# Sharing the second expert table's rows between partitions: another partner in the first half, and a level in the second half, in an 8-core hybrid layer with product-key experts

## The edit

In the first half the partner is 16 partitions away (near, a matrix made from the identity), not 64; in the second half it is still the one 64 away. `to_near` and `to_opposite`, constants from the host, say who begins; they replace `choose_sides`, which worked out the like on VectorE. For the second half turns are replaced by a level: each partition's number of empty places over both halves, corrected by what was shared in the first, is summed by a matmul with `apart_engines` over a group of eight partitions (same bits 6 and 4 to 2 of the number), minus the same sum of the group 64 away. A sixteenth of that difference, with the partition's own share of places, sets how many of the rows in question one partner of the pair takes before the other takes the rest. The matrices are made on VectorE after the second half's choice of experts.

```diff
 SMALL: ... + ("turns", 4)
+        to_near, to_opposite, even_step = (turns[:, i:i + 1] for i in range(3))
+        near, apart_engines = q_sb[:, 0:P], q_sb[:, P:2 * P]
-        SIDE = col(24)
+        IDLE, IDLE_THEN, COME, GONE, MINE, LEVEL, BOTH, SIGN = (col(24 + i) for i in range(8))
...
-                def partners(g, values):
-                    return nc.tensor.matmul(ps[:, PARTNER_BANKS[g], 0:values.shape[-1]], partner, values, start=True, stop=True)
+                def partners(g, values, at=0):
+                    return nc.tensor.matmul(ps[:, PARTNER_BANKS[g], at:at + TOPK], (near, partner)[g], values,
+                                            start=True, stop=True)
                 def swap_unused(g):
                     pe.wait_ge(unused_known, g + 1)
+                    if g == 1:
+                        nc.tensor.matmul(ps[:, PARTNER_BANKS[g], TOPK:TOPK + 1], apart_engines, IDLE, start=True, stop=True)
                     partners(g, unused).then_inc(partner_known, 1)
                 def even_out(g):
...
-                    nc.tensor.matmul(ps[:, SPREAD_BANKS[g], :], partner, going.rearrange("p k t -> p (k t)"),
+                    nc.tensor.matmul(ps[:, SPREAD_BANKS[g], :], (near, partner)[g], going.rearrange("p k t -> p (k t)"),
...
-                def choose_sides():
...
+                def make_matrices():
+                    tens = lambda ap: ap.rearrange("p (h a l) -> p h a l", h=4, a=2)
+                    for a in range(2):
+                        nc.vector.tensor_copy(tens(near)[:, :, a, :], tens(ident)[:, :, 1 - a, :])
+                    thirty_two, sixteen = cand[:, 0:32], cand[:, 32:48].rearrange("p (s e) -> p s e", s=2)
+                    difference = cand[:, 48:64].rearrange("p (s e) -> p s e", s=2)
+                    chain(nc.vector.tensor_reduce(thirty_two, ident.rearrange("p (m b) -> p m b", b=4), AX_X, ALU.add))
+                    chain(nc.vector.tensor_reduce(sixteen, thirty_two.rearrange("p (s f e) -> p s e f", s=2, f=2), AX_X, ALU.add))
+                    for s in range(2):
+                        last = nc.vector.tensor_tensor(difference[:, s, :], sixteen[:, s, :], sixteen[:, 1 - s, :], ALU.subtract)
+                    chain(last)
+                    for s in range(2):
+                        last = nc.vector.tensor_copy(
+                            apart_engines.rearrange("p (s f e b) -> p s f e b", s=2, f=2, e=8)[:, s, :, :, :],
+                            difference[:, s, :].unsqueeze(1).unsqueeze(3).broadcast_to([P, 2, 8, 4]))
+                    last.then_inc(matrices, 1)
+                    nc.vector.tensor_scalar(SIGN, to_opposite, -2.0, 1.0, ALU.mult, ALU.add)
+                def take_turns():
+                    chain(nc.vector.tensor_scalar(flip, one_of_two, -2.0, 1.0, ALU.mult, ALU.add))
+                    chain(nc.vector.tensor_tensor_scan(turn, flip, one_of_two, 0.0, ALU.mult, ALU.add))
+                    chain(nc.vector.scalar_tensor_tensor(out=here, in0=turn, scalar=to_near, in1=one_of_two,
+                                                         op0=ALU.is_equal, op1=ALU.mult))
+                def take_up_to_level():
+                    nc.vector.scalar_tensor_tensor(out=flip, in0=unused, scalar=0.0, in1=one_of_two,
+                                                   op0=ALU.is_equal, op1=ALU.mult, accum_out=MINE)
+                    chain(nc.vector.tensor_tensor_scan(turn, ONES[:, 0:TOPK], one_of_two, 0.0, ALU.mult, ALU.add))
+                    nc.vector.scalar_tensor_tensor(out=BOTH, in0=turn[:, TOPK - 1:TOPK], scalar=to_opposite, in1=even_step,
+                                                   op0=ALU.mult, op1=ALU.add)
+                    chain(nc.vector.scalar_tensor_tensor(out=LEVEL, in0=ps[:, PARTNER_BANKS[1], TOPK:TOPK + 1], scalar=1.0 / 16,
+                                                         in1=MINE, op0=ALU.mult, op1=ALU.add))
+                    chain(nc.vector.scalar_tensor_tensor(out=LEVEL, in0=LEVEL, scalar=SIGN, in1=BOTH, op0=ALU.mult, op1=ALU.add))
+                    chain(nc.vector.tensor_scalar(flip, turn, LEVEL, None, ALU.is_lt))
+                    chain(nc.vector.scalar_tensor_tensor(out=here, in0=flip, scalar=to_opposite, in1=one_of_two,
+                                                         op0=ALU.not_equal, op1=ALU.mult))
                 def share_with_partner(g):
                     dve.wait_ge(partner_known, g + 2)
                     chain(nc.vector.tensor_tensor(one_of_two, ps[:, PARTNER_BANKS[g], 0:TOPK], unused, ALU.not_equal))
-                    chain(nc.vector.tensor_scalar(flip, one_of_two, -2.0, 1.0, ALU.mult, ALU.add))
-                    chain(nc.vector.tensor_tensor_scan(turn, flip, one_of_two, 0.0, ALU.mult, ALU.add))
-                    chain(nc.vector.scalar_tensor_tensor(out=here, in0=turn, scalar=SIDE, in1=one_of_two,
-                                                         op0=ALU.is_equal, op1=ALU.mult))
+                    (take_turns, take_up_to_level)[g]()
...
+                def idle_so_far():
+                    chain(nc.vector.tensor_tensor(GONE, GONE, COME, ALU.subtract))
+                    chain(nc.vector.scalar_tensor_tensor(out=IDLE_THEN, in0=IDLE_THEN, scalar=1.0 / (NK * NK), in1=GONE,
+                                                         op0=ALU.mult, op1=ALU.add))
                 def weigh(g):
...
-                    nc.vector.scalar_tensor_tensor(out=unused, in0=kept, scalar=0.0, in1=beyond[:, g, :],
-                                                   op0=ALU.is_equal, op1=ALU.mult).then_inc(unused_known, 1)
+                    if g == 0:
+                        nc.vector.scalar_tensor_tensor(out=unused, ..., accum_out=IDLE_THEN).then_inc(unused_known, 1)
+                    else:
+                        chain(nc.vector.scalar_tensor_tensor(out=unused, ..., accum_out=IDLE))
+                        nc.vector.scalar_tensor_tensor(out=IDLE, in0=IDLE, scalar=1.0 / (NK * NK), in1=IDLE_THEN,
+                                                       op0=ALU.mult, op1=ALU.add).then_inc(unused_known, 1)
...
-                choose_sides()
                 find_shares(0)
...
                 choose(1)
+                make_matrices()
...
                 for k in range(1, 9):
                     dot(1, k)
+                idle_so_far()
                 part_spread(0)
+    turns = [bit(4) ^ bit(0), bit(6) ^ bit(0), (4 * bit(5) + 2 * bit(1) + bit(0)) / 8 + 3 / 32, 0 * bit(0)]
```

More of the change, by code:

```diff
@@ L61 @@
 for _name, _n in (("g_mix", C), ("gate_w", C * 2 * NH), ("b_i", 1), ("b_f", 1), ("start", 1), ("causal", OWN),
+                  ("turns", 4),
                   ("same_token", P), ("taps", 3 * DC // P), ("g_ml", DM // P), ("keys", 2 * NK)):
@@ L95, in hybrid_layer @@
         g_ml = part("g_ml").rearrange("p (c h) -> p c h", h=NH)
+        turns = part("turns")
+        to_near, to_opposite, even_step = (turns[:, i:i + 1] for i in range(3))
         keys = part("keys").rearrange("p (s n) -> p s n", s=2)
@@ L212, in hybrid_layer @@
             sem("unused_known"), sem("partner_known"), sem("parted"), sem("evened"))
+        matrices, partners_of, level_known = sem("matrices"), sem("partners_of"), sem("level_known")
         y_sum_done, y_root_done, out_ready = (
@@ L553, in _ @@
                 pe.wait_ge(constants, 4)
-                partners(0, idx_f[:, :, :].rearrange("p g k -> p (g k)")).then_inc(partner_known, 1)
+                pe.wait_ge(matrices, 1)
+                nc.tensor.matmul(ps[:, PARTNER_BANKS[0], 0:TOPK], near, idx_f[:, 0, :], start=True, stop=True)
+                nc.tensor.matmul(ps[:, PARTNER_BANKS[0], TOPK:2 * TOPK], partner, idx_f[:, 1, :], start=True, stop=True)\
+                    .then_inc(partner_known, 1)
                 count_sharers(0, True, True)
@@ L994, in share_with_partner @@
                     chain(nc.vector.tensor_tensor(one_of_two, ps[:, PARTNER_BANKS[g], 0:TOPK], unused, ALU.not_equal))
-                    chain(nc.vector.tensor_scalar(flip, one_of_two, -2.0, 1.0, ALU.mult, ALU.add))
-                    chain(nc.vector.tensor_tensor_scan(turn, flip, one_of_two, 0.0, ALU.mult, ALU.add))
-                    chain(nc.vector.scalar_tensor_tensor(out=here, in0=turn, scalar=SIDE, in1=one_of_two,
-                                                         op0=ALU.is_equal, op1=ALU.mult))
-                    nc.vector.scalar_tensor_tensor(out=come, in0=unused, scalar=0.0, in1=here, op0=ALU.is_gt, op1=ALU.mult)
+                    (take_turns, take_up_to_level)[g]()
+                    nc.vector.scalar_tensor_tensor(out=come, in0=unused, scalar=0.0, in1=here, op0=ALU.is_gt, op1=ALU.mult,
+                                                   accum_out=COME)
                     chain(nc.vector.tensor_tensor(go, one_of_two, here, ALU.subtract))
                     nc.vector.tensor_tensor(come, come, to_partner[:, g, :], ALU.mult)
```

(16 more changed lines are left out.)

## The program it belongs to

```python
def peer_ffn(xn, w_query, sub_keys_1, sub_keys_2, expert_u, expert_v):
    ...
    idx = jnp.take_along_axis(i1, a, axis=-1) * N_KEYS + jnp.take_along_axis(i2, bsel, axis=-1)
    gate = jax.nn.softmax(sc.astype(jnp.float32), axis=-1).astype(xn.dtype)
    def block(args):
        xb, ib, gb = args
        u = jnp.take(expert_u, ib, axis=0)
        act = jax.nn.gelu(jnp.einsum('td,thkd->thk', xb, u), approximate=False)
        vv = jnp.take(expert_v, ib, axis=0)
        return jnp.einsum('thk,thkd->td', gb * act, vv)
```

## The kernel as it stood

| | before |
|---|---|
| time, median of 3 runs (range) | 472.15 us (470.47 to 473.21) |
| span of the profiled execution, slowest core (5) | 464.4 us |
| spans of the 8 cores | 461.6 to 464.4 us |
| mean granted TensorE clock, die 0 / die 1 | 0.715 / 0.726 |
| busy, core 5: PE / DVE / POOL / ACT | 61% / 34% / 15% / 12% |
| gathers of the two tables (software queue) | 56.86 MB, 36.2% of the DMA engines' span |
| all DMA traffic | 152.13 MB, mean 328 GB/s |

### One profiled run, no edit

How to read it: one execution, slowest core, us unless ns; L and a number is a source line. 1 busy time by engine, 2 the same in 40 slices (tenths; PEclk the granted TensorE clock), 3 DMA queues, 4 the chain that set the end, 5 groups by cost and what they waited for, 6 DMA issues and landing times.

```text
span 464.4 us, 4873 instructions; the slowest of 8 cores (461.6 to 464.4 us)
## 1 busy us (share of the span) xinstructions
PE 283.6 (61%) x1740; PEld 118.9 (26%) x1740; DVE 156.9 (34%) x339; ACT 57.7 (12%) x98; POOL 68.2 (15%) x76
## 2 busy tenths in 40 slices
PE   0499879656956566557547657324305476698674
PEld 0396344111822122101013225123102122132011
DVE  0323111000401000000020074779999899940001
ACT  3421210000001000200000003006022150001000
POOL 2100000000000000000000012334413243457100
PEclk9999899999975655565657567557655597979657
DMA  7999999999999999999999999999999999999991
GB/s 215 334 339 346 337 339 346 343 308 338 344 345 341 350 347 316 334 339 346 344 344 342 344 310 339 339 341 335 349 343 343 320 342 329 337 339 341 335 316 64
DMA packets 22639, 152.13 MB, mean 328 GB/s; under 512 B 3768, under 2 KB 4024, under 8 KB 4156
## 3 DMA queue, kind: packets, MB, share of 16 engines
q1 hardware_dynamic: 13104, 94.51, 60.2%
q0 software_dynamic: 9216, 56.86, 36.2%
q10 hardware_dynamic: 296, 0.45, 0.4%
HBM read 161.80 MB, written 0.26 MB: 349 GB/s over the span
## 4 chain that ended last, share of the span: by engine, by line
SPq 34%; DMA 23%; issue 14%; DVE 13%; PE 12%; ACT 1%; DVEq 1%; POOL 0%; POOLq 0%; ACTq 0%
SPq L261 34%; DMA ring<-weights 15%; DMA ring<-expert_v,v_idx 6%; DVE xnT L925 5%; PE ps L362 3%; DVE x_nat L933 3%; DMA x_nat<-x_window 2%; PE ps L327 2%; PE ps L577 2%; PE ps L352 1%; PE ps L479 1%; PE ps L525 1%; ACT x_nat L601 0%; PE ps L342 0%; PE ps L369 0%
## 5 line engine op out<-in xcount | busy, mean ns | idle before, releaser
L327 PE MATMUL ps<-ring,xnT 128*32 128x256 f32 (+1 forms) x512 | 67.3, 552 | 32.2 <-DMA ring<-weights 32.2
L925 DVE SCALAR_TENSOR_TENSOR xnT<-ring,ps 128x2048 f32<-128x2048 f32 x32 | 71.3, 2283 | 0.2 <-DVE x_nat L916 0.2
L299 POOL DMA_INDIRECT ring<-expert_u,idx x32 | 30.2, 943 | 208.7 <-DVE idx L885 151.7
L577 PE MATMUL ps<-ring,x_nat 128*32 128x512 f32 x256 | 40.8, 750 | 16.1 <-DMA ring<-expert_v,v_idx 15.1
L327 PEld LDWEIGHTS ps<-ring,xnT 128*32 128x32 f32 (+1 forms) x512 | 23.9, 139 | 75.3 <-issue 72.6
L455 PE MATMUL ps<-ring,mixT 128*32 128x512 f32 x128 | 29.1, 996 | 19.5 <-DMA ring<-weights 17.9
L308 POOL DMA_INDIRECT ring<-expert_v,v_idx x32 | 32.4, 1013 | 35.8 <-DVE xnT L925 22.7
L327 PE MATMUL ps<-ring,work 128*32 128x256 f32 x256 | 24.0, 521 | 15.0 <-DMA ring<-weights 15.0
L533 PE MATMUL ps<-work,rows 128*128 128x512 f32 x8 | 6.6, 1004 | 23.4 <-DVE x_nat L969 23.4
L577 PEld LDWEIGHTS ps<-ring,x_nat 128*32 128x32 f32 x256 | 7.6, 119 | 47.8 <-issue 47.7
L479 PE MATMUL ps<-ident_twice,x_nat 128*128 128x128 f32 x64 | 11.4, 356 | 11.4 <-DVE idx L885 11.4
(11 more groups left out here) (249 smaller groups left out, 284.9 us busy)
## 6 DMA issues: line engine op xcount, KB each, us to landing
ring<-weights SPq DMA_DIRECT2D x88, 1024.0 KB, 33.5
x_nat<-x_window SPq DMA_DIRECT2D x2, 1024.0 KB, 9.8
ring<-expert_u,idx POOLq DMA_INDIRECT x32, 18.8
ring<-expert_v,v_idx POOLq DMA_INDIRECT x32, 17.7
smalls<-small ACTq DMA_DIRECT2D x1, 297.5 KB, 8.4
out<-work SPq DMA_DIRECT2D x1, 128.0 KB, 1.7
out<-work ACTq DMA_DIRECT2D x1, 128.0 KB, 1.8
sxT<-gains ACTq DMA_DIRECT2D x1, 18.0 KB
```

The costliest lines, as they stand in the source:

```text
L299: pool.indirect_dma_start(ring[:, slot(n), :], None, expert_u, bass.IndirectOffsetOnAxis(ap=idx[:, g, k:k + 1], axis=0))\
L327: last = nc.tensor.matmul(ps[g * rows_of:(g + 1) * rows_of, bank, 0:width], lhs(k, g), w[:, kk * 1024 + g * width:kk * 1024 + (g + 1) * wi ...
L577: last = nc.tensor.matmul(ps[b * OWN:(b + 1) * OWN, 4, :], spread[:, g, k, :], v[:, b * BLOCK:(b + 1) * BLOCK], start=False, stop=g == 1 a ...
L925: nc.vector.scalar_tensor_tensor(out=products[k % 2], in0=u, scalar=1.0, in1=x_rep, op0=ALU.mult, op1=ALU.mult, accum_out=dots[:, g, k:k + ...
```

## Measured

Run time went up by 0.55%.

| | before | after |
|---|---|---|
| time, median of 13 runs each (range) | 473.21 us (470.47 to 475.40) | 475.61 us (472.45 to 477.22) |
| ratio after / before, 95% interval | | 1.0055 [1.0033, 1.0076] |
| profiled execution: slowest core, span of the cores | 464.4 us, 461.6 to 464.4 us | 474.2 us, 466.0 to 474.2 us |

The change made the kernel slower by 0.55%.

A forecast was written before the change was run, and what follows sets the result against it. The prediction took the DMA engines to bound the kernel where the change acts: 472.15 us less 0.6 us for evener engines, with the added VectorE work hidden, gave 471.5 us, range 469.2 to 473.4 us.

The forecast's parts named there:

- bound by the DMA engines there, at about 334 GB/s: Where the change acts, from 400 to 420 us: all DMA engines busy at 334 GB/s, so they bound the kernel.
- a gather waits 26 us behind others, so none of it reaches the end.: Second half's indices, second table: about 2 us later from added VectorE work, hidden by the gather queue, costing nothing.
- some six small operations: VectorE around the second half's sharing: about six chained operations, 0.31 us from one to the next, about 2 us later.
- the matrices weigh up against the old choice of sides: On VectorE: making the new matrices was set equal to the dropped choice of sides, so no net time.
- GpSimd issues the gathers well ahead: Gathers of the second table: issued early enough that only when the engine with most rows is through counts.
- The expected gain of 0.6 us from evener engines: End of the gather traffic: perfectly even engines could gain about 2 us; the change gets a quarter to a third, 0.6 us.
- The strongest way to the other side: One core's fullest engine gets four more rows, 1.6 us, with VectorE work partly showing: 474.6 us; chance of slower 0.11.

## Review

### Why the prediction was wrong

The prediction was 471.5 us, 469.2 to 473.4, no change to speak of; measured were 475.61 us beside 473.21 us of before, slower by 0.55% [0.33%, 0.76%]. The main cause is VectorE's added work: it delays the second table's indices for the second half by 3.4 us, which is more than the queue of gathers can bridge then, and the DMA engines, which bind the kernel there, stand idle. With that work alone and the rows where they were, the kernel was slower by 0.37% [0.13%, 0.62%] on one chip and 0.42% [0.26%, 0.57%] on another; with the rows moved and the work cut, it took 466.31 us where the change took 469.60 us on the same chip. Of the 4.1 us between forecast and result, 1.1 us is the base: the kernel before was taken as 472.15 us, the median of 3 runs, and is 473.21 us over 13. In the table the old sharing is the partner 64 away with turns, the new one the near partner with the level.

| kernel | from the first table's first gather to the second table's first one for the second half | ratio to before |
|---|---|---|
| before, two traces | 134.0, 135.2 us | 1 |
| the change, two measurements | 137.8, 138.1 us | 1.0055, 1.0060 |
| old sharing with all of the new work, two chips | 137.9, 137.7 us | 1.0037, 1.0042 |
| new sharing, VectorE's work cut, two chips | 134.1, 134.5 us | 1.0007, 0.9985 |
| near partner alone (no level), no added work | 134.3 us | 0.9988 |

**That the kernel is bound by the DMA engines there, at about 334 GB/s, was right**, and it is what makes the gap cost time: engines that are always busy can't make up for idle time.

**The step that failed: "a gather waits 26 us behind others, so none of it reaches the end."** The 26.26 us are those of a gather issued at 427.75 us, when GpSimd had just put 13 others into the queue one after the other. The indices in question are due at 411 us, after a stretch without any issue (from 406.56 to 410.99 us before). By then only the first half's last gathers are left. The packets show how much: when the second half's first gather was issued, the queue still held 4.8 us of transfers for the 16 engines (mean of the cores before; 3.0 us in a second trace of that kernel). After the change it was 0.7 us, and on core 0 only 15 packets. A new gather doesn't bring data at once either: on cores 0 and 2 of the change's trace, where the queue ran empty, its first packet came 2.0 us after the issue and its first row after 2.4 and 3.2 us. The Trainium skill's page "DMA: Bandwidth & Descriptors", section "Anatomy of one DMA — SWDGE (gpsimd) path", gives a fixed part of about 2.0 us for setup and completion of such a transfer together, and puts most of it behind the last byte. These traces don't agree with that share: 2.0 us pass before the first packet alone. So of the 4.8 us some 2.8 us were to spare, or 1.0 us of the 3.0 us. The time up to that gather grew by 3.8 us against the first trace and by 2.6 us against the second; by both, an estimate, 1.0 to 1.6 us of gap are to be expected that weren't there. The engines don't run out all at once, so more is missing: in the 20 us around that gather the idle time of an engine went from 0.2 and 1.2 us to 3.4 us. The measured loss was 2.4 us.

**The size of the work was read too small.** The prediction set it at about 2 us for some six small operations, with "the matrices weigh up against the old choice of sides". The small operations were about right: 0.6 us for the count of empty places and 1.3 us on the way to the indices. The term set at nothing without a look at the waits was the matrices. In the trace before, the choice of sides ends at 284.22 us and VectorE then still waits 2.87 us for ScalarE: it cost nothing. The matrices stand where VectorE never waits, between the second choice of experts and the dot products, and take 1.5 us. Together it is 3.4 us. Cutting part of it (matrices copied by ScalarE, the count set among the dot products) gave 1.0025 [0.9999, 1.0051] of before, in between, with an interval too wide to tell.

**"GpSimd issues the gathers well ahead" holds from 412 us on, but not at 411 us.** The Trainium skill's page "Perfetto Trace Analysis", section "Optimization Strategy", says to find the gaps of the engine that one tunes, and which semaphore ends them. By that test nothing is in the way at 411 us before: the DMA engines have no gap (core 5, a share of 1.02 from 408 to 412 us). But GpSimd's gather at 410.99 us had waited 3.45 us for VectorE's indices: the producer of gathers was already waiting, and only the backlog hid it.

```profile
408.00:412.00 4.00, 3.53 (x17) 0.77 (x10) 2.58 (x13) 0.00 (x0) 1.01 (x1) 0.50 1.02 311
...
410.99 1.37 POOL L308 DMA_INDIRECT ring<-expert_v,v_idx  x1 [3.45 <-DVE v_idx L1005]
```

**The expected gain of 0.6 us from evener engines wasn't found.** With the added work cut or set into waits, the new sharing took 1.0007 [0.9991, 1.0023] and 0.9985 [0.9968, 1.0002] of before, the near partner alone 0.9988 [0.9964, 1.0012]. On one chip, with the same few steps of VectorE set between dot products, the old sharing took 466.23 us and the new one 466.24 us. A ratio of 1, no gain at all, lies within all three intervals; a gain of 0.13%, which the 0.6 us would be, lies within two of them and just outside the first. That the groups of eight partitions of the change are what one engine serves is what the Trainium skill's page "DMA: Bandwidth & Descriptors", section "The descriptor swizzle", states for a transfer to 128 partitions; no run here shows it, since the packets don't name their engine. The engine time missing in the last 15 us before the last row is 3.1 us before and 2.6 us after, but also 2.7 us with the old sharing and the new work, so it doesn't tell the arrangements apart.

**The strongest way to the other side, as the prediction had it, was a chance arrangement of the rows with the work showing in part.** The work was the main cause, and it was no addition to a fuller engine. What is left for the arrangement is small: with the same work as the old sharing, the change is 0.18% above it in the ratios to before, in both measurements and each time within the intervals; in the medians of the one chip that ran both it is 1.28 us, 0.27%. With the work cut the two arrangements take the same. Whether the new arrangement costs something where the gap is open stays open.

### What to carry to other kernels

How long a delay is hidden is read at the moment at which it falls, not from the longest wait in the queue: take what the queue still holds when the late transfer is issued, less the time from that issue to its first packet (here 4.8 or 3.0 us less 2.0 us). Where a producer stops issuing for some us and starts again, look at the backlog first. Once it is used up, preparation costs nearly its whole time: here a second half's first gather that came 3.6 us earlier gave 3.3 us back (469.60 to 466.31 us). And small operations are priced by where they stand: the choice of sides, in front of a wait, had cost nothing, and the matrices, between instructions that never wait, cost their whole 1.5 us.

### What was not expected of the hardware

The kernel before took 473.1 us on one chip and 466.4 us on two others. On the slower one its first gather came at 282.0 us in the one trace taken there; in the traces of the nearest kernels on the faster ones it came at 276.3 to 277.6 us, so some 5 of the 6.7 us would lie ahead of the gathers, in the stage of the weights. But the first trace of the kernel before has its first gather at 276.7 us, in a run of 470.5 us, so an early start alone doesn't make the whole difference. What does stays open. The change cost about the same in both settings (0.55% and 0.60%).

On six cores in three traces a pause of 0.4 us or more in GpSimd's queue separates the last packet of the gathers ahead from the first one of the gather just issued. That first packet came 1.9 to 2.0 us after the issue, and the first 8 KB row 2.1 to 3.2 us after it.
